# Twenty input-projection tiles in pairs by seven block products on two token thirds, in an encoder step of differential attention and gated linear attention

## The edit

The last 20 of the 45 projection tiles are taken in 10 pairs. A pair's weights are cut into four blocks (two tiles by two halves of the contraction). On the token thirds 1 and 2 the 2 x 2 x 2 block product is made by seven products, with four sums of weight blocks made for each pair by GpSimd and four sums of token blocks made once, early (GpSimd, VectorE, ScalarE; two of them rest in DRAM until the first pair). Third 3 keeps its four block products, so a pair takes 11 blocks of 12 matmuls. Eight weight parts are split for a pair, each half as large as a tile; nine evictions write the results, three of them on VectorE adding to what stands there. The evicted tiles' tanh or scaling is done over two thirds in a later instruction. Tiles change places: six `mg` tiles lie in the second half of the recurrence, the first head's tiles behind it. Branch B's input is loaded in two halves late in the attention, and its split waits on the last pair's blocks rather than on a special order of the last tile.

```diff
+BLOCKS = 11
+UNITS = 9
+UNIT_OF = {1: 0, 3: 1, 4: 2, 5: 3, 6: 4, 7: 5, 8: 6, 9: 7, 10: 8}
+PARTS = 8
+PART_OF = (0, 1, 2, 0, 3, 4, 1, 5, 6, 3, 7)
+PLACE_OF = (0, 1, 2, 3, 2, 0, 2, 1)
+USED_BY = (7, 8, 9, 10, 2, 3, 5, 6)
+PARTS_AT = {0: (3,), 3: (4,), 4: (5,), 6: (6,), 7: (7,), 8: (8,), 9: (9,), 10: (10,)}
+SUMS_AT = {0: (0, 1), 1: (2,), 4: (3,)}
+BORDER = (2, 0, 1)
...
-        "gla1": heads(0)[0:3] + mg(6, 9),
-        "third": mg(9, 10),
-        "att": [("dg", 0)] + heads(1) + mg(10, 11) + heads(2) + mg(11, 12) + heads(3) + mg(12, 16),
+        "gla1": mg(6, 12),
+        "third": heads(0),
+        "att": heads(1) + heads(2) + mg(12, 14) + heads(3) + mg(14, 16),
...
+        if kind == "pair":
+            block(i, th)
+            return
...
+    def block(p, x):
+        n = BLOCKS * p + x
+        for i in SUMS_AT.get(x, ()):
+            stages.append(("sum", p, i))
+        for i in PARTS_AT.get(x, ()) if n else (2, 3):
+            q, i = divmod(PARTS * p + i, PARTS)
+            if q < PAIRS:
+                stages.append(("part", q, i))
+        if x == 5:
+            stages.append(("rawfree", p))
+        if n == BLOCKS * PAIRS - 1:
+            stages.append(("split", len(tiles)))
+        stages.append(("block", p, x))
+        if later:
+            stages.append(later.pop(0))
+        if x in UNIT_OF:
+            stages.append(("out", p, x))
+        if x >= 9:
+            t = NSTD + 2 * p + x - 9
+            if tiles[t][0] in POSTED:
+                stages.append(("post", t))
+            finished(t)
+        if p == PAIRS - 1 and x in (6, 8, 10):
+            stages.append(("bsplit", BORDER[x // 2 - 3]))
...
+        def block_parts(p, i):
+            order = [2, 3, 0, 1]
+            for _ in range(p % 3):
+                order = [order[0], order[2], order[3], order[1]]
+            slot = order[PLACE_OF[i]]
+            return WRH[:, slot, :, :], WRL[:, slot, :, :]
+        def raw_block(p, f, d):
+            return raw[(NSTD + 2 * p + 1 - f) % 2][:, KH * d:KH * (d + 1), :]
...
+        def block_source(p, i):
+            if i < 4:
+                return raw_block(p, i // 2, i % 2)
+            return raw_block(p, 1, 0) if i == 5 else WS[:, i % 2 if i == 7 else 1 - i // 6, :, :]
+        T1, T2, T3 = (slice(TH * n, TH * (n + 1)) for n in range(3))
+        def moving(x):
+            if x in (7, 8, 9):
+                return (XD[0], (SUMH, SUML), XD[1])[x - 7]
+            d, cols = {0: (0, T3), 1: (1, T3), 2: (0, T3), 4: (1, T3), 3: (0, T1), 5: (0, T2), 6: (1, T1), 10: (1, T2)}[x]
+            return XH[:, KH * d:KH * (d + 1), cols], XL[:, KH * d:KH * (d + 1), cols]
+        def conv_place(n):
+            return OAB_flat[:, KH * TH * n:KH * TH * (n + 1)].rearrange("p (k t) -> p k t", k=KH)
+        def conv_parts(c):
+            if c == 2:
+                flat = BLA[:, :, :].rearrange("p h t -> p (h t)")
+                return [flat[:, KH * TH * n:KH * TH * (n + 1)].rearrange("p (k t) -> p k t", k=KH) for n in range(2)]
+            return ((SUMH, SUML), XD[0], None, XD[1])[c]
+        conv_sum = [conv_place(n) for n in (2, 0, 1, 2)]
+        def block_bank(x):
+            return PJ[(3 * NSTD + (x > 0 and x % 2 == 0)) % 2][:, 0:TH]
...
+                elif kind == "rawfree":
+                    p = st[1]
+                    ahead = 0 if p + 1 < PAIRS else 1
+                    for f in (ahead, 1 - ahead):
+                        sp.wait_ge(s_sum, 4 * (p + 1))
+                        if f:
+                            sp.wait_ge(s_plo, PARTS * p + 6)
+                        load_w(pair_tile(p + 1, f))
...
+                    sp.wait_ge(s_sc, 2 * NTT * 3)
+                    if st[1]:
+                        filled(sp, ("aV", 2, NTT - 1))
+                        filled(sp, ("cache", 3))
+                    sp.dma_start(OBS[:, 2 * st[1]:2 * st[1] + 2, :].rearrange("p h t -> p (h t)"),
+                                 ob_dram[:, 2 * T * st[1]:2 * T * (st[1] + 1)]).then_inc(s_obld, 16)
...
+                elif kind == "part":
+                    p, i = st[1], st[2]
+                    if i >= 4:
+                        act.wait_ge(s_sum, 4 * p + (2, 3, 1, 4)[i - 4])
+                    else:
+                        raw_ready(act, pair_tile(p, i // 2))
+                    if p or i >= 4:
+                        act.wait_ge(s_blk, BLOCKS * (p - (i < 4)) + USED_BY[i] + 1)
+                    else:
+                        act.wait_ge(s_unit, units_done(NSTD - 2 + i // 2))
+                    nc.scalar.activation(block_parts(p, i)[0], block_source(p, i), ACT.Copy).then_inc(s_phi, 1)
+                elif kind == "out" and st[2] in (1, 3, 4, 5, 7, 9):
+                    p, x = st[1], st[2]
+                    t = pair_tile(p, 1 if x in (4, 7, 9) else 0)
+                    bank = block_bank(x)
+                    if x in (1, 4):
+                        place_free(t)
+                    act.wait_ge(s_blk, BLOCKS * p + x + 1)
+                    act.wait_ge(s_uout, pair_unit(p, UNIT_OF[x]))
+                    if x in (3, 5, 7):
+                        nc.scalar.activation(raw_output(t)[:, T1 if x == 3 else T2], bank, ACT.Copy).then_inc(s_uout, 1)
+                    else:
+                        tile_part(t, T1 if x == 9 else T3, bank)
...
+                elif st[0] == "sum":
+                    p, i = st[1], st[2]
+                    A11, A12, A21, A22 = (raw_block(p, f, d) for f in range(2) for d in range(2))
+                    if i == 0:
+                        raw_ready(pool, pair_tile(p, 0))
+                        raw_ready(pool, pair_tile(p, 1))
+                        if p:
+                            pool.wait_ge(s_plo, PARTS * p - 1)
+                        nc.gpsimd.tensor_tensor(WS[:, 0, :, :], A21, A22, ALU.add).then_inc(s_sum, 1)
+                    elif i == 1:
+                        if p:
+                            pool.wait_ge(s_plo, PARTS * p)
+                        pool.wait_ge(s_sum, 4 * p + 1)
+                        nc.gpsimd.tensor_tensor(WS[:, 1, :, :], WS[:, 0, :, :], A11, ALU.subtract).then_inc(s_sum, 1)
+                    elif i == 2:
+                        pool.wait_ge(s_plo, PARTS * p + 3)
+                        nc.gpsimd.tensor_tensor(A21, A21, A11, ALU.subtract).then_inc(s_sum, 1)
+                    else:
+                        pool.wait_ge(s_plo, PARTS * p + 5)
+                        nc.gpsimd.tensor_tensor(WS[:, 1, :, :], A12, WS[:, 1, :, :], ALU.subtract).then_inc(s_sum, 1)
+                elif st[0] == "ca":
+                    c = st[1]
+                    if c == 0:
+                        pool.wait_ge(s_xl, 2 * KD_)
+                    else:
+                        pool.wait_ge(s_cl, 1)
+                        pool.wait_ge(s_cs, c)
+                    for n, d, cols in (((0, 0, T2), (1, 0, T1)), ((2, 1, T2),), ((2, 1, T1),))[c]:
+                        last = nc.gpsimd.tensor_tensor(conv_place(n), XH[:, KH * d:KH * (d + 1), cols].bitcast(F),
+                                                       XL[:, KH * d:KH * (d + 1), cols].bitcast(F), ALU.add)
+                    last.then_inc(s_ca, 1)
...
+                elif kind == "part":
+                    p, i = st[1], st[2]
+                    hi, lo = block_parts(p, i)
+                    dve.wait_ge(s_phi, PARTS * p + i + 1)
+                    nc.vector.tensor_tensor(lo, block_source(p, i), hi.bitcast(F), ALU.subtract).then_inc(s_plo, 1)
+                elif kind == "out" and st[2] in (6, 8, 10):
+                    p, x = st[1], st[2]
+                    dst = raw_output(pair_tile(p, 1 if x == 8 else 0))[:, T1 if x == 6 else T2]
+                    dve.wait_ge(s_blk, BLOCKS * p + x + 1)
+                    dve.wait_ge(s_uout, pair_unit(p, UNIT_OF[x]))
+                    nc.vector.tensor_tensor(dst, block_bank(x), dst, ALU.add).then_inc(s_uout, 1)
+                elif kind == "cs":
+                    c = st[1]
+                    dve.wait_ge(s_ca, (1, 2, 2, 3)[c])
+                    if c:
+                        dve.wait_ge(s_cs, c)
+                    to, left, right = ((2, 0, 1), (0, 0, 2), (1, 1, 0), (2, 2, 1))[c]
+                    nc.vector.tensor_tensor(conv_place(to), conv_place(left), conv_place(right), ALU.subtract).then_inc(s_cs, 1)
+                elif kind == "cl":
+                    c = st[1]
+                    hi, lo = conv_parts(c)
+                    dve.wait_ge(s_ch, c + 1)
+                    if c == 2:
+                        dve.wait_ge(s_cs, 4)
+                    nc.vector.tensor_tensor(lo[:, :, :], conv_sum[c], hi[:, :, :].bitcast(F), ALU.subtract).then_inc(s_cl, 1)
...
-                elif kind == "ulo":
-                    t, th = st[1], st[2]
-                    u = unit_no(t, th)
-                    if th == 0:
-                        pe.wait_ge(s_wlo, t + 1)
-                    pe.wait_ge(s_uout, u - 1)
-                    for k in range(KD_):
```

(67 more changed lines are left out.)

260 lines of the change are left out of this document (177 added, 83 removed).

## The computation

```python
def project(x, g_in, w_in, w_alpha_up, b_alpha):
    xn = rmsnorm(x, g_in)
    h = xn @ w_in
    dq, dk, dv, dg, gq, gk, gv, gg, ga, mg = jnp.split(h, split_points, axis=-1)
...
def diff_attend(q, k, v, lam, mask):
    s = jnp.einsum('bqhmd,bkhmd->bhmqk', q, k).astype(jnp.float32) * (DA_DK ** -0.5)
    p = jax.nn.softmax(s, axis=-1)
    a = p[:, :, 0] - lam * p[:, :, 1]
    return jnp.einsum('bhqk,bkhv->bqhv', a.astype(v.dtype), v)
...
def merge_branches(x, oa, ob, da_gate, gla_gate, merge_logits, da_norm_g, gla_norm_g,
                   lam_init, w_branch_a, w_branch_b, w_out):
    oa = rmsnorm(oa.astype(x.dtype), da_norm_g) * (1.0 - lam_init)
    oa = oa.reshape(bsz, t, DA_WIDTH) * jax.nn.silu(da_gate)
    ob = rmsnorm(ob.astype(x.dtype), gla_norm_g).reshape(bsz, t, GLA_VW) * jax.nn.silu(gla_gate)
    g_a, g_b = jnp.split(jax.nn.sigmoid(merge_logits), 2, axis=-1)
    mixed = g_a * (oa @ w_branch_a) + g_b * (ob @ w_branch_b)
    return x + mixed @ w_out
```

## The kernel as it stood

| | before |
|---|---|
| median of 3 runs | 928.78 us (928.66 to 928.79) |
| profiled execution's own time | 929.81 us |
| its span | 928.0 us |
| TensorE matmuls busy | 904.6 us (97%), 6664 instructions |
| VectorE busy | 475.1 us (51%) |
| ScalarE busy | 362.1 us (39%) |
| GpSimd busy | 116.8 us (13%) |
| TensorE in the chain that ended last | 92% |
| mean granted TensorE clock | 0.999 |

### Profiler output for the unedited kernel

One profiled execution on the slowest core, in us unless ns is written; L12 is line 12 of the kernel. 1 busy time (PEld: TensorE's weight loads), 2 busy tenths in 40 slices (PEclk: granted clock), 3 DMA queues, 4 the chain that ended last, 5 costly groups with the idle time before them and its releaser, 6 DMA issues.

```text
span 928.0 us, 16661 instructions
## 1 busy us (share of the span) xinstructions
PE 904.6 (97%) x6664; PEld 832.6 (90%) x6664; DVE 475.1 (51%) x1103; ACT 362.1 (39%) x879; POOL 116.8 (13%) x210
## 2 busy tenths in 40 slices
PE   5999999999999999999999999999999999999997
PEld 4799999989999999999899989998998999988885
DVE  6523477741217776244563555445638775751224
ACT  6655344431335444134443344334425333430011
POOL 2001133310102332000000000000000002530000
PEclk9999999999999999999999999999999999999999
DMA  8021013122110213251132201221114235741222
GB/s 280 8 66 46 24 47 94 47 70 78 46 46 24 67 34 96 60 197 29 41 141 75 68 8 47 75 76 47 47 47 147 86 94 162 214 153 45 91 91 79
DMA packets 85903, 74.11 MB, mean 80 GB/s; under 512 B 4730, under 2 KB 78148, under 8 KB 85572
## 3 DMA queue, kind: packets, MB, share of 16 engines
q1 hardware_dynamic: 85828, 73.06, 25.5%
HBM read 53.32 MB, written 19.73 MB: 79 GB/s over the span
## 4 chain that ended last, share of the span: by engine, by line
PE 92%; DVE 2%; DMA 2%; issue 1%; ACT 1%; POOL 1%; SPq 0%; DVEq 0%; POOLq 0%; ACTq 0%
PE proj_bank L1444 20%; PE proj_bank L1446 19%; PE proj_bank L1445 19%; PE turn_bank L1704 4%; PE score_banks L1671 4%; PE score_banks L1444 4%; PE score_banks L1446 4%; PE score_banks L1445 4%; PE turn_bank L1688 2%; DMA w_raw<-in_w_out 2%; PE turn_bank L1560 1%; PE turn_bank L1619 1%; PE score_banks L1604 1%; PE turn_bank L1622 1%; DVE branch_out L1297 1%
## 5 line engine op out<-in xcount | busy, mean ns | idle before, releaser
L1444 PE MATMUL proj_bank<-x_hi,w_hi 128*128 128x352 f32 x1032 | 342.7, 332 | 0.0
L1446 PE MATMUL proj_bank<-x_hi,w_lo 128*128 128x352 f32 x1032 | 331.8, 322 | 0.0
L1445 PE MATMUL proj_bank<-x_lo,w_hi 128*128 128x352 f32 x1032 | 331.2, 321 | 0.0
L1444 PEld LDWEIGHTS proj_bank<-x_hi,w_hi 128*128 128x128 f32 x1032 | 194.1, 188 | 2.2 <-issue 0.4
L1445 PEld LDWEIGHTS proj_bank<-x_lo,w_hi 128*128 128x128 f32 x1032 | 194.5, 188 | 0.0
L1446 PEld LDWEIGHTS proj_bank<-x_hi,w_lo 128*128 128x128 f32 x1032 | 193.8, 188 | 0.0
L635 DVE TENSOR_TENSOR w_lo<-w_raw,w_hi 128x1024 fp32r<-128x1024 f32 x49 | 59.9, 1222 | 64.9 <-ACT w_hi L631 64.9
L1003 ACT ACTIVATE probs<-score_banks,softmax_stats 128x128 f32<-128x128 f32 (+8 forms) x72 | 51.2, 712 | 77.1 <-DVE softmax_stats L1351 61.2
L1058 POOL TENSOR_TENSOR decays<-log_decay 128x128 f32<-128x128 f32 (+1 forms) x122 | 47.2, 420 | 151.2 <-ACT log_decay L940 151.2
L1073 POOL TENSOR_TENSOR stats<-stats,minus_half 128x1 f32<-128x1 f32 (+1 forms) x36 | 19.7, 547 | 366.5 <-DVE stats L1384 366.5
L1348 DVE TENSOR_REDUCE softmax_stats<-score_banks 128x1 f32<-128x128 f32 (+8 forms) x72 | 51.6, 717 | 18.4 <-PE score_banks L1675 18.1
(11 more groups left out here) (196 smaller groups left out, 1424.3 us busy)
## 6 DMA issues: line engine op xcount, KB each, us to landing
w_raw<-in_w_in SPq DMA_DIRECT2D x44, 512.0 KB, 4.1
merge_tanh_scratch<-feature_stage SPq DMA_DIRECT2D x16, 528.0 KB, 3.1
feature_stage<-merge_tanh_scratch SPq DMA_DIRECT2D x10, 528.0 KB, 3.6
x_rows<-in_x_prompt SPq DMA_DIRECT2D x8, 512.0 KB, 6.6
w_raw<-in_w_out SPq DMA_DIRECT2D x8, 512.0 KB, 4.7
branch_out<-in_x_prompt SPq DMA_DIRECT2D x8, 512.0 KB, 3.6
out<-branch_out SPq DMA_DIRECT2D x8, 512.0 KB, 2.6
tokens_stage<-merge_tanh_scratch SPq DMA_DIRECT2D x6, 528.0 KB, 3.6
```

The costliest lines, as they stand in the source:

```text
L1444: nc.tensor.matmul(out, wh, xh, start=first, stop=False)
L1445: nc.tensor.matmul(out, wh, xl, start=False, stop=False)
L1446: return nc.tensor.matmul(out, wl, xh, start=False, stop=last)
```

## Expected

The prediction took TensorE to bound the kernel, its matmuls busy 97% of the span: 928.8 us less 19.2 us of dropped matmuls plus 3 us for waits, token sums and weight reload gives 912.6 us, range 906 to 921 us.

## Timing with the edit

The kernel now needs 0.99% more time.

The changed kernel takes 938.11 us (937.35 to 938.92, 4 runs) against 928.78 us: 1.0099 times the time before, 95% interval 1.0082 to 1.0117. It is slower by 9.3 us, where 16.2 us less were forecast.

The account below looks back on a forecast made before the run.

Parts of the forecast that it names:

- the weight reload: Reloading weights in the middle of a pair; covered by the 3 us allowed in all, with no size of its own.
- The last term: Allowance of 3 us in all for bank waits, early token sums and the weight reload in the middle of a pair.
- The count of matmuls: In the projection pairs: 132 matmuls instead of 144, so ten pairs drop 120 of 0.16 us, 19.2 us on TensorE's path.
- Everything added goes to engines with room: Added splits, evictions and sums fit on VectorE, ScalarE and GpSimd, at about half load or less in the attention stretch.
- The late waits: At the pairs' bank handovers: blocks last 1.92 us, not 3.84; evictions of 0.46 us fit, waits within the 3 us.
- the prediction's case for a slower kernel: 80 tight bank handovers each hold TensorE 0.3 us, returning 24 us: about 934 us; chance of slower 0.11.

## Review

### Why the prediction was wrong

The forecast was 912.6 us, 16.2 us faster; the kernel became 9.3 us slower, 938.11 against 928.78 us. The forecast was a sum: 928.8 us, less 19.2 us of matmuls, plus 3 us "in all" for waits, the early token sums and the weight reload. The last term failed: against the bare count of 909.6 us the kernel lost 28.5 us. The main cause, and the largest single one: the change put a preparation of its own, the sums of token blocks, into the first 120 us of the kernel, where the forget gates' serial chain on the other engines had just kept up with TensorE, and that alone cost 13.2 us. With the token sums left out, the pairs and all else kept, the kernel took 924.9 us, faster than before. Another 12.0 us went from 372 us on, to VectorE's and ScalarE's queues that the pairs filled and to a merge-gate load that they made late; 3.3 us were not traced.

**The count of matmuls was right.** 120 matmuls of 0.16 us each, 19.2 us, all on TensorE's path. TensorE has 120 instructions fewer, and when the work around them was taken away in steps, the time fell to 912.9 us, with all block products and bank handovers in place: 16 of the 19.2 us show. That this lies next to the forecast's 912.6 us is chance, since that kernel leaves out the very work for which the forecast allowed 3 us.

**"Everything added goes to engines with room" is the step that failed.** It was argued from the attention stretch, where the other engines stand at about half load or less, and from the rows of one attention step. The token sums do not run there but in the first 120 us. In that part TensorE is fed by a chain: rows are scaled by VectorE, transposed, split, turned into gate logarithms on ScalarE and VectorE, and only then can the recurrence start. Before, TensorE had no gap from 60 to 120 us (60.00 us busy); with the token sums it is busy for 54.86 us, at a clock of 0.97. The token sums, one part of the 3 us allowed, took 13.2 us.

Of these, about 5 us are GpSimd holding VectorE, a cost that the prediction did not have. GpSimd's first two adds (7.21 us) overlap two row scalings on VectorE, which take 4.34 us instead of 1.40. TensorE waits 1.82 us for them, and then pays more in clock: its granted clock is at 0.57 from 34 to 42 us, most of that time at the lower of its two levels (1.2 GHz of 2.4), and projection matmuls start 0.29 us apart instead of 0.16. Putting these adds later and changing nothing else gave 933.4 us, and moving all four adds to VectorE 932.95 us. The Trainium skill, page "SBUF — State Buffer", section "Who interferes with whom", says that VectorE and GpSimd share a pair of SBUF ports, and that where a VectorE instruction in a mode that uses both its port pairs meets one of GpSimd, the one issued first has the shared pair for its whole length and the other stands still. The rows here agree, 4.34 against 1.40 us; in which mode the scalings run, no row shows.

The other 8 us are left when GpSimd has no part in the token sums, and the trace shows plain queue order: subtractions of 1.6 us on VectorE and copies of 1.4 us on ScalarE stand in front of the gate chain. A step of the chain on ScalarE that began 1.65 us after the one on VectorE now begins 6.6 us after it, behind such a subtraction and such a copy. The second token tile of the recurrence starts at 114.9 us with the adds on VectorE, against 107.7 before and 107.6 without token sums. The split in 5 and 8 is a difference of runs; no run left out the subtractions alone.

**The late waits were mis-sized, and come by another mechanism than the one I feared.** A block is half as long as a unit was, so its PSUM bank must be emptied in half the time; the prediction's case for a slower kernel was 80 such tight handovers, 24 us at worst, 934 us. The time came out near that, but not by that cause: waits of projection matmuls for an eviction of their bank come to about 1.2 us in the trace (0.8 for VectorE, 0.4 for ScalarE), and the kernel of 912.9 us has all the handovers. Of the weight reload, the third part of the 3 us, the trace shows no wait for a pair's weights. VectorE had less room than the argument gave it: from 500 to 690 us its load rose from 52% to 75%. What TensorE waited for most was the attention's turn bank, the PSUM bank of its transposes, whose evictions stand in VectorE's queue among the pairs' work. Taking that work away step by step, each from the kernel before it:

| left out or moved | time | step |
|---|---|---|
| (the change as it is) | 938.1 us | |
| token sums | 924.9 us | -13.2 |
| weight sums of the later pairs (GpSimd) | 922.1 us | -2.8 |
| weight sums of the first pair, and the four extra weight parts of every pair | 920.95 us | -1.1 |
| adding evictions cut to 16 columns; branch B's low split left out, its last third and first weights earlier | 918.1 us | -2.9 |
| first merge gate loaded earlier | 912.9 us | -5.2 |

The step of 1.1 us is hardly clear of the runs' spread.

The last row was nowhere in the prediction. A merge gate is an `mg` tile after its tanh; it rests in DRAM and is loaded again for the first evictions of branch B. Before, the last merge tile but one ended a whole tile ahead of the last, and the first gate's load left at 698.68 us for an eviction at 715.69 us. In pairs both tiles end within the last two blocks. The load waits for the tenth block and for the store of the tile that ends there, leaves at 714.05 us, lands 4.5 us later, and the first eviction of branch B comes at 719.87 us. VectorE of the changed kernel there:

```profile
718.07 0.75 DVE L1657 SCALAR_TENSOR_TENSOR probs<-probs,softmax_stats,probs 128x512 f32<-128x512 f32 x1
718.74 1.22 DVE L801 TENSOR_TENSOR w_lo<-w_raw,w_hi 128x1024 fp32r<-128x1024 f32 x1
719.87 0.51 DVE L1610 SCALAR_TENSOR_TENSOR mix_b<-merge_gate_stage,proj_bank 128x352 f32<-128x352 f32 x1
720.30 0.34 DVE L1686 SCALAR_TENSOR_TENSOR branch_out<-turn_bank,branch_norm_gains,da_gate 128x128 f32<-128x128 f32 x1
```

The eviction that frees the turn bank (720.30) stands last, and TensorE waits 2.68 us for it. Its clock is below full over this stretch too (0.96 from 690 to 730 us). Here the gate load lands at about 718.5 us and VectorE's weight split ends at 719.96, so taking away only one shows little: with branch B's splits and first weights moved to earlier places the kernel took 925.8 us, with the low splits left out besides 924.2, against 924.9 without either. In the 924.2 us kernel VectorE then stood idle for 3.66 us until the gate load landed. I had expected 5 to 7 us from that and was wrong twice, until VectorE's idle time showed the DMA.

Both waits of that load are of the change's own making in part. The gate that it loads is merge tile 8, stored long before, so the wait for the last pair's store is one of the program's order and not of the data. The wait for the tenth block is needed in the changed kernel: the place of the loaded gate in SBUF (`merge_gate_stage`) lies over the second pair of token differences, which that block still reads. The tenth block's last matmul starts at 709.61 us, so without another place the load could leave some 4 us earlier, and no more.

The clock's share can be estimated from the stretches: 0.06 of 60 us, 0.03 of 60 us and 0.04 of 40 us are 7 us, a quarter of the 28.5 us, all behind waits of TensorE.

What stays open: the earlier gate load was run only on the kernel with nearly all added VectorE work left out, so how much it would give the changed kernel by itself was not measured. Of the kernels that do all of the change's work, the fastest took 932.95 us, so no run shows that the seven products can be made to pay. Of the 3.3 us between 912.9 us and the bare count (928.8 - 19.2 = 909.6 us) the trace shows single waits under 1 us in the attention, not traced further.

### What to carry to other kernels

A saving on the bottleneck engine is paid for where its preparation runs, so read the load of the other engines from the stretch in which the added work will stand, and look for a serial chain there; the share of the span or of another stretch does not show it. Units that end closer together take away slack from whatever is stored, loaded and evicted behind them: list what the old order let finish between the last two units, and which later load now lies over memory that the new work still reads. When a wait names an engine, look at that engine's own row for idle time; if it has some, the cause is one step further back, and two causes that end together show only when both are taken away.

### What the runs showed of the hardware

GpSimd's adds lengthen VectorE's instructions with SBUF sources while they overlap: two scalings took 4.34 us instead of 1.40, and low splits of 128x512 beside weight sums up to 2.37 us instead of 0.69, although GpSimd is busy for only 20% of the span. TensorE's granted clock fell behind some of its waits in these kernels: behind the wait of 2.68 us at the passage to branch B it was at the lower level for some 3.4 us (0.60 on average from 720 to 722 us, 0.54 from 722 to 724), in a stretch that is otherwise full, and it stays at 1.00 there in the kernel without that wait. Behind the waits of 1.29 and 1.68 us shortly before, it stayed at 1.00; behind the 1.82 us at 34 us it fell. So less waiting need not give time back: with 4.6 us in two waits there the clock fell twice, with 5.6 us in three waits once, and the kernels took about the same time (925.8 and 924.9 us).
